# A hybrid decoder layer on eight cores: SyncE transfers reordered, a second buffer for projected sample rows, and a later wait for the sample stores

### What is the reference?

```
merged = gate0*(y_pool @ w_pool_out) + gate1*(y_ssd @ w_ssd_out) + gate2*(y_att @ w_att_out)
y = RMSNorm(x + merged @ w_out)
```

### What was edited?

Seven edits:

1. `sp_setup` is issued ahead of the sample rows.
2. X1's token-major rows get a buffer of their own, `rows1`, over `ypool` and the memory key buffer `kf0`; `dve_grp` for g = 1 then waits for their store. BC1's rows wait for QU0's as before.
3. The 448 KB copy goes behind all rides, which is directly ahead of tile 0's merge.
4. In tile 0's merge "rows" is split up. All three `s_stc` loads come first, then the pooling history `r0`, `r1` (`sp_s_r`, now in the memory of `xr[0]`, `xr[1]`), then `sp_nextnorm`; `sp_out_in` comes last. `pe_sL` waits for the history alone, all others for `s_u` as well.
5. Tile 1: `sp_out_in` after `sp_sV_first`. Tiles 2 and 3: `sp_nextnorm` after the store of state tile 6, `sp_out_in` after that of tile 20.
6. `sample_done` waits for the last reader of the memory that the seam writes; the stores are awaited after the convolution loop (`sample_out`).
7. POOL issues the slab load for the seam at n = 4, not 5.

```diff
+    def rows_of(name):
+        return {"X0": stg2[1], "X1": rows1}.get(name, stg2[0])
...
+                if g == 1:
+                    e.wait_ge(*at("rowsX_out", "X1"))
...
+        sample_out(e, t - 1)
...
-                if n == 5:
+                if n == 4:
                     next_slab(e, "BC0", t)
...
+        if t == 0:
+            e.wait_ge(*filled("spt", 3, 1))
         for j in range(2):
             e.dma(xr[j].a(0), xp_d.a((t * 512 + j * 128) * 1024, [1, 1024])).then_inc(*mark("xr%d_in" % j, t, j, by=16))
...
-            before = [x for x in RIDE[:n] if ride_tm(x) and x != "X0"]
-            if before and name != "X0":
+            before = [x for x in RIDE[:n] if ride_tm(x) and x not in ("X0", "X1")]
+            if name == "X1":
+                e.wait_ge(*at("kv0_out", 0))
+                e.wait_ge(*at("kvb", 0, 1, 0))
+            elif before and name != "X0":
                 e.wait_ge(*at("rows_out", before[-1]))
...
         if t == 0:
-            e.wait_ge(*at("ypool_out"))
+            e.wait_ge(*at("phead", "s", 3, 1))
         elif t == 1:
-            e.wait_ge(*at("yaT_out"))
+            e.wait_ge(*freed("vo", 15))
         elif t == 2:
             for n in range(27, 32):
                 e.wait_ge(*at("h%d_out" % h_of(n), n))
-            e.wait_ge(*at("ysT_out", 1))
+
+    def sample_out(e, t):
+        if t >= 0:
+            e.wait_ge(*at(*[("ypool_out",), ("yaT_out",), ("ysT_out", 1)][t]))
...
+    def sp_s_r(e):
+        e.wait_ge(*freed("grp", 0, 7))
+        e.wait_ge(*freed("o", 0, 7))
+        e.wait_ge(*ride_out("AP3"))
+        e.dma(sm.r0.a(0), bass.AP(stp_d.h, 0, [[1024, 128], [1, 1024]])).then_inc(*mark("r_in", "r", by=16))
+        e.dma(sm.r1.a(0, [1, 1024], np_=112), bass.AP(stp_d.h, 128 * 1024, [[1024, 112], [1, 1024]])).then_inc(*mark("r_in", "r", by=16))
...
-            e.wait_ge(*at("r_in"))
+            e.wait_ge(*at("r_in", "r"))
...
             sp_s_conv(e, 1)
-            rows()
             sp_s_stc(e, 1)
             sp_s_stc(e, 2)
+            sp_s_r(e)
+            sp_nextnorm(e, t, 0)
             sp_s_sel(e)
...
             for g in range(4):
                 sp_sL(e, g)
+            sp_out_in(e, t)
             sp_sL_last(e)
         elif t == 1:
             sp_sK_first(e)
-            rows()
+            sp_nextnorm(e, t, 0)
             sp_sV_first(e)
+            sp_out_in(e, t)
...
-            rows()
             sp_sS_yd(e, o // 16)
...
+                if n % 32 == 6 and t < 3:
+                    sp_nextnorm(e, t, 0)
+                if n % 32 == 20:
+                    sp_out_in(e, t)
...
-        sp_norm(e, "s", 0, xs_d, 0)
         sp_setup(e)
+        sp_norm(e, "s", 0, xs_d, 0)
...
-        e.dma(bass.AP(pool_s_d.h, 0, ...
-        for name in RIDE[3:]:
-            sp_ride(e, name)
+        for name in RIDE[3:]:
+            sp_ride(e, name)
+        e.dma(bass.AP(pool_s_d.h, 0, ...
```

More of the change, by code:

```diff
@@ L327, in build @@
     kf1 = sb.alloc("kf1", 512, F32)
+    sb.ptr = at_yp + 2048
+    rows1 = sb.alloc("rows1", 512, F32)
+    def rows_of(name):
+        return {"X0": stg2[1], "X1": rows1}.get(name, stg2[0])
     sb.ptr = at_ysT + 4096
@@ L2074, in act_ride @@
             key = ("rt", name)
-            before = [x for x in RIDE[:n] if ride_tm(x) and x != "X0"]
-            if before and name != "X0":
+            before = [x for x in RIDE[:n] if ride_tm(x) and x not in ("X0", "X1")]
[3 more added lines that the diff above has]
+            elif before and name != "X0":
                 e.wait_ge(*at("rows_out", before[-1]))
             e.wait_ge(*filled(*key))
-            e.act(stg2[name == "X0"].a(0, [1, tm[1]]), pf[bd.of(*key)].a(0, [1, tm[1]]), AF.Copy).then_inc(*free(*key))
+            e.act(rows_of(name).a(0, [1, tm[1]]), pf[bd.of(*key)].a(0, [1, tm[1]]), AF.Copy).then_inc(*free(*key))
     def sp_ride(e, name):
@@ L2086, in sp_ride @@
             e.wait_ge(*freed("rt", name))
-        src = stg2[name == "X0"].h
-        done = "rowsX_out" if name == "X0" else "rows_out"
+        src = rows_of(name).h
+        done = "rowsX_out" if name in ("X0", "X1") else "rows_out"
         if name[:2] == "QU":
@@ L2153, in __init__ @@
             sb.ptr = R2
-            self.r0, self.r1, self.u = [sb.alloc("s_" + n, 1024, F32) for n in ("r0", "r1", "u")]
+            self.r0, self.r1, self.u = xr[0], xr[1], sb.alloc("s_u", 1024, F32)
             assert sb.ptr <= end_R2
@@ L2845, in sp_sL_first @@
             e.dma(sm.u.a(g * 256, [1, 256]), spx("QU%d" % g, 256, 256)).then_inc(*mark("r_in", by=16))
-        e.dma(sm.r0.a(0), bass.AP(stp_d.h, 0, [[1024, 128], [1, 1024]])).then_inc(*mark("r_in", by=16))
-        e.dma(sm.r1.a(0, [1, 1024], np_=112), bass.AP(stp_d.h, 128 * 1024, [[1024, 112], [1, 1024]])).then_inc(*mark("r_in", by=16))
     def sp_sL(e, g):
@@ L3091, in sp_merge @@
     def sp_merge(e, t):
[L3092 to L3095, removed]
         if t == 0:
@@ L3381, in sp_program @@
         e.dma(nw_bc.a(0), bass.AP(nw_d.h, 0, [[0, 128], [1, 1024]])).then_inc(*mark("nw_in", 0, by=16))
+        sp_setup(e)
         sp_norm(e, "s", 0, xs_d, 0)
-        sp_setup(e)
         for j in range(2):
@@ L3412, in sp_program @@
         e.wait_ge(*at("rows_out", "QU3"))
-        e.wait_ge(*at("rowsX_out", "X0"))
+        e.wait_ge(*at("rowsX_out", "X1"))
         for j in range(4):
```

### What did one profiled run look like?

One profiled execution on the slowest core, in us unless ns is written; L12 is line 12 of the kernel. 1 busy time (PEld: TensorE's weight loads), 2 busy tenths in 40 slices (PEclk: granted clock), 3 DMA queues, 4 the chain that ended last, 5 costly groups with the idle time before them and its releaser, 6 DMA issues.

```text
span 1915.0 us, 32416 instructions; the slowest of 8 cores (1861.7 to 1915.0 us)
## 1 busy us (share of the span) xinstructions
PE 1480.0 (77%) x10050; PEld 782.4 (41%) x10050; DVE 1022.3 (53%) x1650; ACT 863.4 (45%) x1665; POOL 542.0 (28%) x748
## 2 busy tenths in 40 slices
PE   2486999868567878958777878867786888888885
PEld 1243545434233444435333444434443334445543
DVE  2534667546236777712236667733346567754333
ACT  2444565523124666635214666633334556643421
POOL 3012133411222324410112323443311223444311
PEclk9788999979788999989888999988988889999988
DMA  9297576863435879569796554377753644348854
GB/s 181 58 167 136 110 145 114 150 176 120 137 110 114 141 122 132 133 162 202 176 215 144 101 95 88 87 213 203 219 163 97 133 88 89 89 138 260 239 180 176
DMA packets 129814, 277.79 MB, mean 145 GB/s; under 512 B 14560, under 2 KB 87584, under 8 KB 110432
## 3 DMA queue, kind: packets, MB, share of 16 engines
q0 software_dynamic: 32320, 187.25, 48.8%
q1 hardware_dynamic: 97328, 88.47, 15.3%
HBM read 359.71 MB, written 55.02 MB: 217 GB/s over the span
## 4 chain that ended last, share of the span: by engine, by line
PE 40%; DMA 23%; DVE 12%; issue 11%; ACT 7%; SPq 4%; POOL 1%; DVEq 1%; ACTq 0%; POOLq 0%
PE psb L102 34%; DMA ssm_s<-s_h0n 6%; PE psb L101 3%; SPq L152 3%; DVE cacc L130 3%; DMA slab<-ck 3%; PE psb L105 3%; DMA slab<-wcat 2%; DMA A_bc<-alog 2%; DMA s_h0n<-sts 2%; DVE t L120 2%; DMA slab<-cv 1%; DMA s_stc<-stc 1%; DMA pool_s<-stg 1%; ACT E L117 1%
## 5 line engine op out<-in xcount | busy, mean ns | idle before, releaser
L102 PE MATMUL psb<-hT,slab 128*128 128x512 bf16 x2560 | 612.0, 391 | 37.8 <-ACT stg L117 15.0
L102 PEld LDWEIGHTS psb<-hT,slab 128*128 128x128 bf16 x2560 | 251.1, 100 | 336.9 <-issue 77.1
L130 DVE SCALAR_TENSOR_TENSOR cacc<-cext,cwT,cacc 128x512 f32<-128x512 f32 x288 | 233.1, 816 | 27.5 <-ACT cext L117 6.6
L120 POOL TENSOR_TENSOR xdd<-xdt,ecd 128x512 bf16<-128x512 bf16 x64 | 69.6, 1087 | 371.2 <-DVE xdt L120 261.0
L102 PE MATMUL psb<-slab,hT 128*128 128x512 bf16 x512 | 126.7, 397 | 37.7 <-DMA slab<-wcat 29.0
L130 DVE SCALAR_TENSOR_TENSOR MT<-E,CBm 128x512 bf16<-128x512 f32 x128 | 102.8, 814 | 94.1 <-ACT E L117 92.3
L117 ACT ACTIVATE gt<-psb 128x512 f32<-128x512 f32 x96 | 56.5, 597 | 210.6 <-PE psb L102 210.6
L102 PE MATMUL psb<-ysT,slab 128*128 128x512 bf16 x512 | 119.3, 391 | 3.5 <-DMA slab<-wb 3.4
L117 ACT ACTIVATE cacc<-psb,cbT,cwT 128x512 f32<-128x512 f32 x96 | 74.9, 780 | 84.0 <-PE psb L102 77.6
L120 DVE TENSOR_TENSOR s_h0n<-s_h0n,psb 128x512 f32<-128x512 f32 x64 | 42.9, 685 | 116.4 <-POOL s_h0n L120 61.4
L120 POOL TENSOR_TENSOR s_h0n<-s_h0n,s_cdg 128x512 f32<-128x512 f32 x64 | 68.2, 1073 | 113.5 <-ACT s_h0b L117 113.4
(11 more groups left out here) (328 smaller groups left out, 2804.3 us busy)
## 6 DMA issues: line engine op xcount, KB each, us to landing
slab<-wcat POOLq DMA_DIRECT2D x84, 1024.0 KB, 12.2
slab<-wb POOLq DMA_DIRECT2D x62, 1024.0 KB, 8.1
wb<-wcat POOLq DMA_DIRECT2D x16, 1024.0 KB, 14.2
s_h0n<-sts SPq DMA_DIRECT2D x64, 256.0 KB, 5.1
ssm_s<-s_h0n SPq DMA_DIRECT2D x64, 256.0 KB, 6.2
xt<-xp SPq DMA_DIRECT2D x22, 512.0 KB, 8.5
slab<-ck POOLq DMA_DIRECT2D x8, 1024.0 KB, 15.0
slab<-cv POOLq DMA_DIRECT2D x8, 1024.0 KB, 13.2
```

What stands on the lines that cost most here:

```text
L102: return self.e.matmul(out, lhsT=lhsT, rhs=rhs, start=start, stop=stop)
L120: return Dry() if self.e is None else self.e.tensor_tensor(out=out, in0=in0, in1=in1, op=op)
L130: return Dry() if self.e is None else self.e.scalar_tensor_tensor(out=out, in0=in0, scalar=scalar, in1=in1, op0=op0, op1=op1)
```

### What were the times without the change?

| | us |
|---|---|
| median of three runs (1908.92 to 1918.39) | 1910.16 |
| the profiled execution | 1916.73 |
| its span, slowest core (core 3) | 1915.0 |
| spans of the eight cores | 1861.7 to 1915.0 |
| PE busy on core 3 | 1480.0 (77%) |
| DVE, ACT, POOL busy | 1022.3, 863.4, 542.0 |
| bytes moved by DMA on core 3 | 277.79 MB, mean 145 GB/s |

### Did it help?

Faster: a run takes 3.4% less time than it did.

The changed kernel takes 1851.38 us (median of four runs, 1847.76 to 1917.51) where the kernel before takes 1914.28 beside it (four runs). The ratio is 0.9656, 95% interval 0.9613 to 0.9699. In some executions the cores of one die run at a lower clock, and one of the four runs on each side did (1917.51 and 2004.77): the ratio leaves them out. The forecast was 1848, the range 1826 to 1878. The total is right; several of its terms are not (the start, slab ZS0, tile 1's merge, the state tiles, and the price of the copy), and they cancel. The profiled execution took 1852.08, its slowest core is again core 3.

A forecast was written before the change was run, and what follows sets the result against it. PE was taken as stopped by single long waits, nearly all on DMAs issued late or into full queues. Core 3's terms sum to -62: 1915.0 to 1853, plus 1.7, less 6.6, gives 1848 us; range 1826 to 1878.

The forecast's parts named there:

- start: Kernel start: parameter tiles go first, but sample rows then land at about 55.8 us and PE waits for them; +4 us.
- slab ZS0: Three seams: the slab load issued 5.1 us earlier shortens PE's wait at each; -15 us.
- tile 1's merge: Merge of tile 1: K loads lose 1.5 MB of rows beside them, V loads get it; 0 us.
- state tiles: Tile 2's merge: the 15.4 us wait goes but for 1, two row batches cost 4.2 each; -6 us.
- X1's buffer: Tile 0's slots: PE's whole 15.0 us wait for a staging buffer goes, with none in its place; -15 us.
- convolution history: Tile 0's merge: 8.6 us of waiting goes, but the copy ahead of the first s_stc load costs 5.7; -4 us.
- pooling history: Tile 0's merge: of PE's 16.0 us wait some 6.5 stay, because s_u still lands at about 501; -7 us.
- seams 1 and 3: Seams of tiles 1 and 3: DVE's dt no longer awaits the sample store, about 8 us earlier each; -16 us.
- clock: Whole kernel: fewer long waits, after each of which PE runs 3 to 5 us at 1.2 GHz; -3 us.
- first rival: Kernel start: the rates come early, core 3 loses its 17.6 us wait and core 0 sets 1835 us; chance 0.17.
- The sign named ahead for a wrong step: Kernel start: A_bc and xs_t both landed by 30 us on all cores would show the forecast wrong.
- second rival: Whole kernel: PE arrives earlier but the transfers don't, so other waits come up; -38 us, 1872 us, chance 0.24.

The follow-up runs named there:

- e2: Changed kernel with the sample rows issued ahead of the seven parameter tiles again; ratio 0.9664 to the kernel before.
- e5: Kernel before with only X1's rows given a buffer of their own, the 448 KB copy left ahead of the rides; ratio 0.9925.
- e6: Changed kernel with the 448 KB copy issued behind tile 0's output rows, in tile 1's slots; ratio 0.9686 to the kernel before.
- e7: e6 with tile 0's pooling history and next tile's rows put behind the six convolution blocks; ratio 0.9658 to the kernel before.
- e9: Kernel before with only the sample stores awaited after the convolution loop; ratio 0.9895.
- e10: Kernel before with only the seam's slab ZS0 asked for one loop step sooner; ratio 0.9944.
- e12: e8 with the 448 KB copy in tile 2's slots and tile 1's weight slab casts begun three slots later; ratio 0.9569 to the kernel before.
- e3: Changed kernel with tile 1's residual rows back ahead of the attention values; ratio 0.9652 to the kernel before.
- e4: Changed kernel with the row DMAs of tiles 2 and 3 back ahead of the first state store; ratio 0.9694 to the kernel before.
- e8: e7 with the state stages' rows issued in five single steps instead of two batches of three; ratio 0.9650 to the kernel before.
- e1: Changed kernel run again word for word; ratio 0.9644 to the kernel before.

### Why was the prediction right in the sum, and where not?

| step | forecast | core 3 | what the runs showed |
|---|---|---|---|
| start | +4 | -22 | missed, e2 |
| X1's buffer | -15 | -15.0 | right, e5 (-14 in time) |
| convolution history | -4 | -5.1, +2.6 at ACT rb | near by luck: copy over-priced, one wait not seen; e6, e7 |
| pooling history | -7 | -9.1 (16.0 to 6.9) | right |
| seams 1 and 3 | -16 | -17.7 (19.0 to 1.3) | right, e9 (-20) |
| slab ZS0 | -15 | -9.5 | a third missed, e10, e12 |
| tile 1's merge | 0 | +12.4 | mean of the cores +1.5 to +2.9; e3 |
| state tiles | -6 | +0.4 | missed, e4 and e8 |
| clock | -3 | busy time +5.9 | -3.0 on the mean of the cores |

**Start.** The step that failed is the reading of 56 entries, seven DMAs, between 29.0 and 55.8 us on the slowest ring. (An entry is one row's transfer, a ring one engine's share of a queue.) It takes all seven parameter tiles as late. In the trace of before the sixth was not:

```profile
dtb_bc<-dtb SPq DMA_DIRECT2D x1, 16.0 KB, 15.6
```

Issued at 9.65, it landed at 25.3, ahead of the sample rows; A_bc alone came 30 us after it. So there was no queue of 56 entries to be shortened by eight, and nothing to hand on to the sample rows: on core 3 A_bc took 15.2 us and xs_t 14.3.

```profile
xs_t<-xs SPq DMA_DIRECT2D x1, 512.0 KB, 14.3
dtb_bc<-dtb SPq DMA_DIRECT2D x1, 16.0 KB, 15.5
A_bc<-alog SPq DMA_DIRECT2D x1, 16.0 KB, 15.2
```

17.6 us of waiting went, and 4.4 more ahead of it, since nw_bc landed at 20.3 instead of 25.0. This is the event of the first rival (0.17), but not its time: 1835 took the other terms as given. And it is in part luck that core 3 shows it: A_bc was late on three of eight cores in that execution and on none in e5, whose start is that of the kernel before. What holds the last small DMA on one core and not on the next was not settled. It is the one issued last, at 13 to 14 us, before three slabs come into q0 at 20 to 22; with xs_t in that place the worst of 72 cores was 38.6 us. The sign named ahead for a wrong step, both tiles landed by 30 us on all cores, is what came.

**Slab ZS0.** Its own wait did fall by 4.6 to 5.2 at each of the three seams. At seam 1 another came up on core 3 56 us later, behind two casts; on the mean of the cores this second one grew from 1.6 to 5.9 us, and on cores 1 and 2 it is 8.7 and 9.6, a wait of over 8 us as the prediction named it for a sign of being wrong. That was the second rival's mechanism (0.24) in one stage only: PE gets earlier, the queue of slabs doesn't.

**State tiles.** The term was two batches at 4.2 us, 14.4 gained: -6. e8 puts a batch at about 2 us, so that part was not too small. What failed is that the long wait's 14.4 would be kept. On core 3 the other waits of this kind in the stage were 29.1 - 15.4 = 13.7 us before and are 23.9 now, so of the 15.4 only 5.2 went even from the waits. On the mean of the cores they went from 23.7 to 22.8, and in e4, with the batch in front again, they are 24.4; the stage took 169.2 us before and 170.5 and 167.0 (e1) after. That the one long stop used to let the ring fill, and the ring is now late without it, is argued from these numbers, not shown.

**Convolution history.** The total is near and its parts are not. The copy was priced at 5.7 us, by entries going one for one as in the earlier trace rows. On core 3 the first load took 13.1 us after the change and 10.3 before it:

```profile
372.14 10.31 DMA s_stc<-stc
```

That is 2.8 us more with the copy ahead, and over all cores and executions the copy costs 2 us. The step that failed is the 112 entries: the trace has one packet of 28.7 KB per engine. By the Trainium skill ("DMA: Bandwidth & Descriptors", section "Queues, rings and completion order") an engine drains a packet of typically 9 to 17 descriptors from one queue before it turns to the next, so the copy's seven would pass in a turn, 1.1 us by the estimate made ahead. The trace agrees on the one turn (1.1 to 2.7 us a packet on core 3); the 2 us of the load are nearer to this price than to the one for one that the forecast followed. What the term left out is the selector rows behind the five moved DMAs, 4.8 us on the mean (4.0 in e1), of which e7 gave back 2.5.

**Clock.** Core 3's busy time grew by 5.9 us, 4.6 of it in tile 1's merge. On the mean of the cores it fell from 1476.3 to 1473.3, and to 1470.3 in e1, so the 3 us may be right; nothing here separates them.

**Tile 1.** The forecast of 0 holds for the mean within 3 us. Core 3's +12.4 is 7.8 us more idle time and 4.6 more busy. e3, e2 and e4 speak against the moved rows as its cause (187.7, 181.6 and 184.8 us, two of them with the rows late); why core 3 takes 182 us in this stage in one execution and 197 in another stays open.

Taken together, on core 3 the start gave 26 us more than forecast; tile 1 took 12, the states 6 and the slabs 5 of that, and the small terms about cancel. The sum for core 3 was right because these offset each other, and that is luck. It is not luck for three of the terms: X1's buffer, seams 1 and 3 and slab ZS0, each alone in a kernel (e5, e9, e10), gave 14, 20 and 11 us by their ratios, 45 together, where 46 was forecast.

### What carries over to other kernels?

When a transfer is late, look up the landing of each one around it before you call the queue slow: one late tile of seven is a place in the order, and reordering cures it. A wait on a weight slab is not gained in full by asking for it sooner if bulk work (here casts and a copy that nobody waits for) shares its queue behind; move that work first, and put it where no load is late. Take the price of a transfer from its packets and not from the count of its rows. And where the time is that of the slowest of eight cores, judge a small edit by the mean wait over all cores.

### What did the runs show of the hardware?

- One 16 KB DMA on q1, issued at 13 to 14 us just ahead of three slabs on q0, landed after 45 to 56 us on 9 of 40 cores, while on core 3 the one of the same size issued 3.3 us sooner landed at 25; the other 31 cores had it by 30.1.
- A DRAM to DRAM copy of 448 KB went as 16 packets of 28.7 KB, 1.1 to 2.7 us each on core 3. Beside a slab it delayed the load behind it by 2 us (11.7 against 9.7, five executions of eight cores each), and put beside a run of slabs it added 3 us of waits (9.3 to 12.1) on the mean of the cores.
- Two executions of one kernel differed by 16 us in the mean of the cores' spans. Tile 1's merge took core 3 195.8 us in e1 and 181.6 in e2, on the same chip and with programs that differ only at the start.
